# Seven block products instead of eight for 18 of the 22 gate/up tiles of a SwiGLU FFN

### Which function is being tuned?

```python
def swiglu(h, wg, wu, wd):
    return (jax.nn.silu(h @ wg) * (h @ wu)) @ wd

for i in range(DEPTH):                                   # DEPTH = 2
    xp = xp + 0.5 * swiglu(rmsnorm(xp, norm_ffn1[i]), ffn1_wg[i], ffn1_wu[i], ffn1_wd[i])
    ...  # mixer: attention (layer 0) or convolution (layer 1)
    xp = xp + 0.5 * swiglu(rmsnorm(xp, norm_ffn2[i]), ffn2_wg[i], ffn2_wu[i], ffn2_wd[i])
    ...  # gate by the per-layer embedding; the same for the samples xs
```

### Which lines change?

In each FFN the first 4 feature tiles stay as they were. The other 18 are taken as 9 pairs of tiles. For a pair, the gate matrix (and likewise the up matrix) is a 2 x 2 block matrix (two feature tiles by two halves of the contraction), and the activations are 2 x 2 too (two halves of the contraction by two halves of the tokens). The block product is made of seven products of quadrants and of sums of quadrants (Winograd's form of Strassen's scheme) where eight were used. One such product is 4 k-steps x 3 matmuls of 260 tokens, so a "block" (gate or up of a pair) has 84 matmuls; there are 18 blocks per FFN and 72 in the program, each a straight piece of code without a loop.

- DVE makes four sums of weight quadrants (128 x 512) per block into PSUM, ACT rounds them in two activations of 128 x 1024, and DVE makes their low parts.
- Three single quadrants per block are rounded by ACT; their low parts (128 x 512 each) are made on Pool.
- DVE combines the seven products by five additions of 128 x 260. Two products are copied by ACT to SBUF in between. The product gate times up and its low part are made for a pair at once (128 x 1040).
- The activations are normalised before (ACT applies the gain, Pool multiplies by the RMS factor and makes the four sums of activation quadrants); this runs while PE does the 4 plain tiles.
- Gate/up and down are interleaved: 4 plain tiles and 8 blocks, then a down stage over 12 hidden tiles ("mid"), then 10 blocks, then a down stage over the other 10. x is updated in both.
- A pair's weights come in one transfer of 1 MB per block, in two buffers. In layer 1 Pool's building of convolution diagonals moves into the mid stage of the first FFN.

```diff
+NC = 4
+CHUNK = 12
+PAIRS_1 = (CHUNK - NC) // 2
+PAIRS = (KF - NC) // 2
+BLOCKS_1 = 2 * PAIRS_1
+BLOCKS = 2 * PAIRS
+KA = CHUNK // 2
+KB = (KF - CHUNK) // 2
+QK = KD // 2
+QW = QK * P
...
-        def up_sp(sp, a, layer, wg, wu):
+        raw = [r[:, :, :].rearrange("p j (k i c) -> p (j k) i c", k=QK, i=2) for r in (w_raw2, w_raw)]
...
+        def quadrant(c, i, h):
+            return raw[c][:, h * QK:(h + 1) * QK, i, :]
...
+        C12, C21, C66, C11 = range(4)
+        snap5, snap1 = square[:, 0, 0:HALF], square[:, 0, HALF:T]
+        both57, both16 = square[:, 1, 0:HALF], square[:, 1, HALF:T]
...
+        def pair_load(sp, a, mid, ws, n):
+            q, c = divmod(n, 2)
+            b = a["blk"] + n
+            if b >= 2:
+                sp.wait_ge(sums_ok, 3 * (b - 1))
+                sp.wait_ge(z_lo_ok, 3 * (b - 1))
+            if n == 1:
+                sp.wait_ge(slab_lo, a["slab"] + 2 * NC)
+            if n == BLOCKS_1 + 1:
+                sp.wait_ge(slab_lo, mid["slab"] + 2 * KD)
+            f = NC + 2 * q
+            sp.dma_start(raw[c].rearrange("p k i c -> p k (i c)"),
+                         ws[c].rearrange("(k p) f -> p k f", p=P)[:, :, f * P:(f + 2) * P]).then_inc(pair_in[c], 16)
...
-            for f in range(1, 2):
+            for f in range(1, NC):
                 split_hi(act, n0 + 2 * f, n0 // 2 + f, 0)
-                stat_act(act, a)
+                if f == 1:
+                    stat_act(act, a)
                 silu_act(act, a, f - 1)
                 split_hi(act, n0 + 2 * f + 1, n0 // 2 + f, 1)
                 hidden_hi_act(act, a, f - 1)
-            with act.Fori(2, KF) as f:
-                split_hi(act, n0 + 2 * f, n0 // 2 + f, 0)
-                silu_act(act, a, f - 1)
-                split_hi(act, n0 + 2 * f + 1, n0 // 2 + f, 1)
-                hidden_hi_act(act, a, f - 1)
+                if f == 1:
+                    gained_act(act, layer, which)
...
-            with dve.Fori(1, KF // 2) as half:
-                f = 2 * half
-                step(f, 2)
-                step(f + 1, 0)
+            step(2, 2)
+            step(3, 0)
...
-            with pe.Fori(1, KF // 2) as half:
-                f = 2 * half
-                gate_or_up(f, 0, 0)
-                gate_or_up(f, 1, 1)
-                gate_or_up(f + 1, 0, 2)
-                gate_or_up(f + 1, 1, 3)
...
+        PLAIN = ((0, 0), (1, 1), (1, 0))
+        def plain(t, i):
+            h, b = PLAIN[i]
+            return t[:, h * QK:(h + 1) * QK, b * HALF:(b + 1) * HALF]
+        def forms_pool(pool, a, layer, which):
+            u = at_ffn(a)
+            pool.wait_ge(rms_ok, a["norm"] + 1)
+            for k in range(KD):
+                pool.wait_ge(hg_ok, KD * u + k + 1)
+                pool.tensor_tensor(h_n[:, k, :], h_n[:, k, :], rms[:, :], ALU.mult).then_inc(hn_ok, 1)
+            b11, b22, b21 = (plain(h_n, n) for n in range(3))
+            b12 = h_n[:, 0:QK, HALF:T]
+            pool.wait_ge(hn_ok, KD * (u + 1))
+            pool.tensor_tensor(t_f[:, 0, :, :], b12, b11, ALU.subtract).then_inc(tf_ok, 1)
+            pool.tensor_tensor(t_f[:, 1, :, :], b12, b22, ALU.add).then_inc(tf_ok, 1)
+            pool.wait_ge(tf_ok, 4 * u + 1)
+            pool.tensor_tensor(t_f[:, 2, :, :], b22, t_f[:, 0, :, :], ALU.add).then_inc(tf_ok, 1)
+            pool.wait_ge(tf_ok, 4 * u + 3)
+            pool.tensor_tensor(t_f[:, 3, :, :], b21, t_f[:, 2, :, :], ALU.subtract).then_inc(tf_ok, 1)
...
+        def gained_act(act, layer, which):
+            for k in range(KD):
+                act.activation(h_n[:, k, :], x[:, k, :], ACT.Copy, scale=gain_col(layer, which, k)).then_inc(hg_ok, 1)
...
+        def plain_hi(act, a, i):
+            act.wait_ge(hn_ok, KD * (at_ffn(a) + 1))
+            act.wait_ge(slab_used, a["slab"] + 2 * NC)
+            act.activation(plain(h_hi, i), plain(h_n, i), ACT.Copy).then_inc(b_hi_ok, 1)
...
+        def sums_x(dve, a, n):
+            b, c = a["blk"] + n, n % 2
+            dve.wait_ge(pair_in[c], 16 * (b // 2 + 1))
+            if b:
+                dve.wait_ge(x_lo_ok, b)
+            dve.tensor_tensor(quads(psum(4)), quadrant(c, 1, 0), quadrant(c, 0, 0), ALU.subtract)
+            dve.tensor_tensor(quads(psum(5)), quadrant(c, 1, 0), quadrant(c, 1, 1), ALU.subtract).then_inc(sums_ok, 1)
+        def sum_y(dve, a, n, i):
+            b, c = a["blk"] + n, n % 2
+            dve.wait_ge(sums_ok, 3 * b + i + 1)
+            if b and i == 0:
+                dve.wait_ge(y_lo_ok, b)
+            dve.tensor_tensor(quads(psum(6 + i)), quadrant(c, 0, i), quads(psum(5 + i)), ALU.subtract).then_inc(sums_ok, 1)
+        def x_hi(act, a, n, free=None):
+            b = a["blk"] + n
+            act.wait_ge(sums_ok, 3 * b + 2)
+            act.wait_ge(slab_used, free) if free else act.wait_ge(seven_mm, 7 * b - 5)
+            act.activation(w_hi[:, 0, :].rearrange("p (j c) -> p j c", j=2), ps[:, 2, :, :], ACT.Copy).then_inc(x_hi_ok, 1)
...
+        def x_lo(dve, a, n):
+            dve.wait_ge(x_hi_ok, last_of(a, n))
+            dve.tensor_tensor(w_lo[:, 0, :].rearrange("p (j c) -> p j c", j=2), ps[:, 2, :, :],
+                              w_hi[:, 0, :].bitcast(F32).rearrange("p (j c) -> p j c", j=2), ALU.subtract).then_inc(x_lo_ok, 1)
...
+        SINGLE = ((0, 0), (1, 1), (0, 1))
+        SINGLE_USED = (-4, -1, 0)
...
+        def z_hi_act(act, a, n, i):
+            b, c = a["blk"] + n, n % 2
+            act.wait_ge(pair_in[c], 16 * (b // 2 + 1))
+            if b:
+                act.wait_ge(seven_mm, 7 * b + SINGLE_USED[i])
+            act.activation(quads(z_hi[:, i, :]), quadrant(c, *SINGLE[i]), ACT.Copy).then_inc(z_hi_ok, 1)
+        def z_lo_eng(eng, a, n, i):
+            b, c = a["blk"] + n, n % 2
+            eng.wait_ge(z_hi_ok, 3 * b + i + 1)
+            eng.tensor_tensor(quads(z_lo[:, i, :]), quadrant(c, *SINGLE[i]), quads(z_hi[:, i, :]).bitcast(F32),
+                              ALU.subtract).then_inc(z_lo_ok, 1)
+        def seven_pe(pe, a, n, free=None):
+            b = a["blk"] + n
+            first, prior = free is not None, 5 * (b - 1)
+            def product(out, hi, lo, b_hi, b_lo, start):
+                for k in range(QK):
+                    w = slice(k * P, (k + 1) * P)
+                    for i, (wt, mv) in enumerate(((hi, b_hi), (hi, b_lo), (lo, b_hi))):
+                        ins = pe.matmul(psum(out)[:, 0:HALF], wt[:, w], mv[:, k, :], start=start and k == 0 and i == 0,
+                                        stop=k == QK - 1 and i == 2, skip_group_check=True)
+                ins.then_inc(seven_mm, 1)
+            def sums(j, i):
+                return w_hi[:, j, i * QW:(i + 1) * QW], w_lo[:, j, i * QW:(i + 1) * QW]
+            def single(i):
+                return z_hi[:, i, :], z_lo[:, i, :]
+            def form(i):
+                return t_hi[:, i, :, :], t_lo[:, i, :, :]
+            def own(i):
+                return plain(h_hi, i), plain(h_lo, i)
+            u = at_ffn(a)
+            pe.wait_ge(x_lo_ok, b + 1)
+            if n == 0:
+                pe.wait_ge(t_lo_ok, 4 * u + 1)
+            pe.wait_ge(evac, free) if first else pe.wait_ge(comb_ok, prior + 3)
+            product(C12, *sums(0, 1), *form(0), True)
+            if n == 0:
+                pe.wait_ge(t_lo_ok, 4 * u + 2)
+            if not first:
+                pe.wait_ge(comb_ok, prior + 4)
+            product(C21, *sums(0, 0), *form(1), True)
+            pe.wait_ge(z_lo_ok, 3 * b + 1)
+            if n == 0:
+                pe.wait_ge(b_lo_ok, 3 * u + 1)
+            pe.wait_ge(evac, free + 1) if first else pe.wait_ge(c11_ok, b)
+            product(C11, *single(0), *own(0), True)
+            pe.wait_ge(y_lo_ok, b + 1)
+            if n == 0:
+                pe.wait_ge(t_lo_ok, 4 * u + 4)
+            product(C66, *sums(1, 0), *form(2), True)
+            if n == 0:
+                pe.wait_ge(b_lo_ok, 3 * u + 2)
+            pe.wait_ge(snap_ok, 2 * b + 1)
+            product(C12, *sums(1, 1), *own(1), False)
+            pe.wait_ge(z_lo_ok, 3 * b + 2)
+            pe.wait_ge(comb_ok, 5 * b + 1)
+            product(C21, *single(1), *form(3), False)
+            pe.wait_ge(z_lo_ok, 3 * b + 3)
+            if n == 0:
+                pe.wait_ge(b_lo_ok, 3 * u + 3)
+            pe.wait_ge(snap_ok, 2 * b + 2)
+            product(C11, *single(2), *own(2), False)
...
+        def snap(act, a, n, i):
+            b = a["blk"] + n
+            act.wait_ge(seven_mm, 7 * b + (1, 3)[i])
+            act.activation((snap5, snap1)[i], psum((C12, C11)[i])[:, 0:HALF], ACT.Copy).then_inc(snap_ok, 1)
...
+        def pair_prod(dve, a, q):
+            b = a["blk"] + 2 * q + 1
+            dve.wait_ge(silu_ok, b // 2 + 1)
+            dve.wait_ge(c11_ok, b + 1)
+            dve.wait_ge(comb_ok, 5 * (b + 1))
+            dve.tensor_tensor(up2[:, :, :], gate2[:, :, :], up2[:, :, :], ALU.mult).then_inc(prod_ok, 1)
+        def pair_lo(dve, a, q):
```

(146 more changed lines are left out.)

345 lines of the change are left out of this document (230 added, 115 removed).

### What did one profiled run look like?

The page is one execution under the profiler, slowest core; times in us unless marked ns, Lnnn a source line. Parts: engine busy times, 40 slices in busy tenths (PEclk is TensorE's granted clock), DMA queues, the critical chain, the costliest instruction groups (busy, mean ns, idle before and its releaser), DMA issues. The chain is left out here.

```text
span 2285.3 us, 43475 instructions
## 1 busy us (share of the span) xinstructions
PE 2200.2 (96%) x17965; PEld 2103.6 (92%) x17965; DVE 1096.7 (48%) x1281; ACT 752.6 (33%) x1012; POOL 171.3 (7%) x169
## 2 busy tenths in 40 slices
PE   7999999979998999999999999999999899999998
PEld 7999999967776999999999999999875899999998
DVE  4444433368885444443345444433535644443344
ACT  4222222446663422222234222222212532222223
POOL 2000001010000100000102010001123100000100
PEclk9999999989998999999999999999999999999999
DMA  3333333435663333333223333332654223333322
GB/s 116 90 89 89 101 92 91 148 102 185 222 222 116 98 92 92 92 102 89 86 78 98 108 116 108 103 91 81 169 162 129 68 86 90 91 92 107 88 71 84
DMA packets 378699, 247.65 MB, mean 108 GB/s; under 512 B 8250, under 2 KB 362202, under 8 KB 378616
## 3 DMA queue, kind: packets, MB, share of 16 engines
q1 hardware_dynamic: 365944, 227.44, 33.0%
q0 software_dynamic: 3968, 14.79, 2.6%
q10 hardware_dynamic: 8704, 4.26, 0.7%
HBM read 232.92 MB, written 13.53 MB: 108 GB/s over the span
## 5 line engine op out<-in xcount | busy, mean ns | idle before, releaser
L255 PE MATMUL ps<-h_hi,w_hi 128*128 128x260 f32 x3712 | 757.6, 285 | 13.8 <-DVE w_lo L244 9.3
L255 PE MATMUL ps<-h_hi,w_lo 128*128 128x260 f32 x3712 | 750.3, 284 | 0.0
L255 PE MATMUL ps<-h_lo,w_hi 128*128 128x260 f32 x3712 | 748.8, 283 | 0.0
L240 ACT ACTIVATE w_hi<-w_raw 128x1024 fp32r<-128x1024 f32 (+1 forms) x314 | 353.8, 1127 | 1104.3 <-PE ps L255 1076.5
L255 PEld LDWEIGHTS ps<-h_hi,w_hi 128*128 128x128 f32 x3712 | 575.7, 189 | 26.5 <-issue 11.1
L255 PEld LDWEIGHTS ps<-h_hi,w_lo 128*128 128x128 f32 x3712 | 574.6, 189 | 0.0
L255 PEld LDWEIGHTS ps<-h_lo,w_hi 128*128 128x128 f32 x3712 | 573.5, 189 | 0.0
L244 DVE TENSOR_TENSOR w_lo<-w_raw,w_hi 128x1024 fp32r<-128x1024 f32 (+1 forms) x316 | 418.9, 1326 | 270.8 <-ACT w_hi L240 270.4
L255 PE MATMUL ps<-a_hi,w_hi 128*128 128x260 f32 x1408 | 283.7, 283 | 0.0
L255 PE MATMUL ps<-a_hi,w_lo 128*128 128x260 f32 x1408 | 283.1, 282 | 0.0
L255 PE MATMUL ps<-a_lo,w_hi 128*128 128x260 f32 x1408 | 282.5, 282 | 0.0
(11 more groups left out here) (235 smaller groups left out, 1593.7 us busy)
## 6 DMA issues: line engine op xcount, KB each, us to landing
w_raw<-in_ffn_wg SPq DMA_DIRECT2D x88, 512.0 KB, 3.8
w_raw<-in_ffn_wu SPq DMA_DIRECT2D x88, 512.0 KB, 3.8
w_raw<-in_ffn_wd SPq DMA_DIRECT2D x64, 704.0 KB, 4.4
kc<-in_cache_k SPq DMA_DIRECT2D x32, 512.0 KB, 5.7
vc<-in_cache_v SPq DMA_DIRECT2D x28, 512.0 KB, 6.1
w_raw<-in_attn_w_qkv SPq DMA_DIRECT2D x24, 512.0 KB, 4.7
g<-g_rows POOLq DMA_DIRECT2D x32, 268.0 KB, 5.2
w_raw<-in_ple_w_gate SPq DMA_DIRECT2D x16, 512.0 KB, 3.8
```

The costliest lines, as they stand in the source:

```text
L240: act.activation(w_hi[:, j, 0:cols], w_raw[:, j, 0:cols], ACT.Copy).then_inc(slab_hi, 1)
L255: ins = pe.matmul(out[:, b_, :], a[:, j, w], b[:, k0 + k, b_ * HALF:(b_ + 1) * HALF], start=(first and k == kts[0] and n == 0), stop=(last ...
```

### How long did it take before?

| | before |
|---|---|
| median of 3 runs | 2285.2 us (2283.52 to 2285.88) |
| profiled execution | span 2285.3 us |
| PE busy | 2200.2 us (96%), 17965 matmuls |
| DVE busy | 1096.7 us (48%) |
| ACT busy | 752.6 us (33%) |
| POOL busy | 171.3 us (7%) |
| DMA | 247.65 MB, mean 108 GB/s |

### What was expected?

PE was taken to bound gate/up, busy in all 57 of 57 us at full clock. 2285 us less 103 for removed matmuls plus 20 for entries into blocks and down stages gave 2202 us, range 2185 to 2260.

### Did it help?

New time over old: 0.9827, so faster.

| | before | after |
|---|---|---|
| median | 2284.4 us (2282.2 to 2285.9, 4 runs) | 2245.3 us (2242.9 to 2248.1, 4 runs) |
| ratio | | 0.9827 (0.9813 to 0.9840) |
| profiled span | 2285.3 us | 2243.1 us |
| PE matmuls | 17965 | 17101 (864 = 4 x 18 x 12 fewer) |

A forecast was written before the change was run, and what follows sets the result against it.

The forecast's parts named there:

- The saving itself: Gate/up blocks: 12 of 96 matmuls go, a block falls from 11.47 to 10.04 us, 72 blocks save 103 us.
- the charge for the entries: Two entries into blocks and two into down stages: 4 to 6 us per FFN, about 20 us in all.
- PE stays nearly full within a block: Within a block: DVE's work, about 9.7 us with hold-ups, just fits in PE's 10.04, so PE hardly waits.
- Hold-ups by Pool: Within a block: DVE ops overlapped by Pool additions grow by about 1 us, to 9.7 us of DVE work.
- 2.6 us of ops with both operands in SBUF: Part of DVE's work per block taken as exposed to Pool, overlapped by less than half.
- the rival: In blocks: Pool holds up every DVE op, PSUM readers too; 13.2 us per block, about 2410 us; slower had 0.12.
- 8.7 us per block: DVE's work in a block before hold-ups: 2.8 + 2.5 + 2.2 + 1.2 us, against PE's 10.04.

### Why was the prediction right in kind and wrong in size?

The prediction was 2202 us: 103 us for the matmuls that go, less 20 us for the entries into the blocks and the down stages. Measured 2245.3, for the most part because the first entry into the blocks cost 46 us: PE waits there for a row of DVE work.

- **The saving itself held.** 864 matmuls went, and a matmul still takes 0.120 us in the mid, down and undisturbed block stages; a block that waits for nothing takes 10.13 us, where 10.04 was forecast. That is worth 104 us in four FFNs.
- **The step that failed is the charge for the entries: 4 to 6 us per FFN for four of them, set by judgement.** Measured 11.4, all at the first: PE waited 8.0 us before the first block of each FFN, ran the first 24 matmuls at half clock (granted 0.51, 2.4 us), and lost 1.0 us in the plain tiles. Four times that is 46 us. The other three cost nothing (the first block behind the mid stage took 10.16 us, the two down stages together 0.2 us less than in before). This is the main cause of the miss. The charge wasn't worked out from DVE's list. In front of the first product stand, behind the last plain tile but one, four low parts of 128 x 1040, four weight sums of 128 x 512 and a low part of 128 x 1024, among the plain tile's own: a row from 72.45 to 82.83 us, while PE was done at 74.90.
- **What sets the wait is that row of DVE's work, made longer by Pool; Pool's lateness and the clock are the lesser part.** With one op of the row cut from 1.2 to 0.2 us, the block began 1.0 us earlier. With the norm's gain applied earlier by ACT, Pool ended 4.7 us earlier and the wait fell from 8.0 to 4.2 us, but the plain tiles took 2.0 us longer and the block began 1.85 us earlier. With PE kept busy before the block by 18 added matmuls its clock stayed full, but the block ended only 0.5 us earlier, because PE then waited for DVE. With all of Pool's new work moved to DVE and put in PE's order, the block began 8.5 us earlier and took 17.0 us instead of 12.5, with DVE busy in 16.5 of them. So about 4 us per FFN of the entry were order and Pool, and about 7 stayed. That these are DVE's own work is likely and not shown outright: DVE is busy nearly throughout, and when a copy by ACT was put earlier, PE's wait of 3.5 us came back as 4.15 us at the second block. Whether the work could be spread over the plain tiles, where DVE was busy for 32.1 of 40.9 us, wasn't settled.
- **"PE stays nearly full within a block", which put the loss there at nothing, was right on average and wrong in time.** DVE's work did fit (87.8 us busy in the 103.3 us of ten blocks), but at one place it was late: seven times per FFN PE waited for the third combining addition, 0.49 us with what follows, 14 us in all. Putting one op of 1.2 us behind that addition removed all of it, 2231.1 us.
- **Hold-ups by Pool were foreseen, and their size too.** About 1 us per block was forecast; shrinking Pool's low parts took 1.2 us per block from DVE's busy time. Its 2.6 us of ops with both operands in SBUF left out the fifth addition, which was held up by the largest share (1.06 us for 0.42); so the size came out partly by luck. That only such ops are held up was the forecast's assumption, and the rival, that those reading PSUM are too, was wrong: 0.42 us with and without Pool. What I didn't ask is what Pool's help is worth then: three low parts of 0.69 us per block are taken from DVE, and most of that is lost in being held up. With them back on DVE, Pool's building of diagonals held back and the op above moved, the kernel took 2224.4 us against 2231.1 with the op alone moved, and DVE was busy for only 0.3 us more per block than with Pool's help. Here the Trainium skill, Perfetto Trace Analysis, section Optimizing Scalar/DVE Operations, warns that moving work between these two engines might not help; the runs agree.
- **DVE's durations overstate what it needs.** I took 8.7 us per block as the sum of durations, and later, before the low parts went back to DVE, 2.1 more as too much; with them there DVE was busy for 9.1 us per block and PE didn't wait. In the timeline one op of 0.69 us starts 0.60 us after the other; by that, an estimate, a dozen ops need a microsecond less than their durations say.

The sum as it came out: 104 us saved, 46 lost at the entries, 14 to the late addition, about 2 elsewhere: 42 us between the two profiles.

### What carries over to other kernels?

When a faster inner loop comes with preparation of its own, price the first round like a stage: list the ops that stand before its first product on each engine, and when they can start. Moving element-wise work from DVE to Pool bought little here, since DVE's ops with two operands in SBUF met it; count the held-up time against the work moved. An op that nobody waits for should stand behind the one that PE waits for next.

### What did the runs show of the hardware?

The hold-up is whole, not a sharing: a DVE op of 0.69 us whose neighbour on Pool takes 1.67 us stood for 1.78 us, and one of 0.70 us for 2.92 us beside a Pool op of 3.29; both ended 0.56 us after the Pool op. It goes both ways, and in these cases the op that began later waited: Pool's 128 x 512 low part took 1.29 us where it had begun before DVE's fifth addition (which then took 1.20 us instead of 0.42), and 1.67 where DVE's weight sum had begun before it. The ops, from the timeline of after:

```profile
126.18 1.20 DVE L728 TENSOR_TENSOR up<-square 128x260 f32<-128x260 f32 x1
127.30 0.69 DVE L562 TENSOR_TENSOR ps<-w_raw 128x512 f32<-128x512 f32 x1
127.90 1.78 DVE L563 TENSOR_TENSOR ps<-w_raw 128x512 f32<-128x512 f32 x1
...
125.80 1.29 POOL L607 TENSOR_TENSOR z_lo<-w_raw,z_hi 128x512 fp32r<-128x512 f32 x1 [1.51 <-ACT z_hi L602]
127.45 1.67 POOL L607 TENSOR_TENSOR z_lo<-w_raw,z_hi 128x512 fp32r<-128x512 f32 x1 [0.37 <-ACT z_hi L602]
```

And a wait of PE can cost more than its length: after 8.0 us without a matmul the granted clock was 0.51 for the next 5.27 us, 2.4 us more. Behind shorter waits the clock fell in some cases and not in others. With the normalised activations and their sums made on DVE instead of ACT and Pool, PE waited 2.72 us before the first block of every FFN, and the first product took 2.77 us in the first FFN and 1.56 us in the fourth (the clock is the third number from the end):

```profile
76.26:79.03 2.77, 2.77 (x12) 2.77 (x13) 2.77 (x3) 2.77 (x4) 0.00 (x0) 0.51 1.02 347
1838.42:1839.98 1.56, 1.56 (x13) 1.56 (x13) 1.56 (x2) 1.56 (x3) 0.00 (x0) 1.00 0.95 307
```
